# Router by token tile, one softmax of nine rows, and the embedding product behind the experts

## The diff under test

The second half of W_out's columns is taken tile by tile, with both halves of the contraction of a tile close together; turns of finished tiles stand between. The second norm multiplies by the gain alone ahead of the turn; its inverse root is applied to the logits, and by ScalarE to the rows that are stored for the gathers. The logits are made with tokens on partitions, one tile at a time, from a joint [hi | lo] router weight, and are not turned. Group and expert softmaxes become one softmax over nine rows of eight (the group row and the eight experts' rows), with the best and second best of all nine rows; the group's one-hot then masks. Both choices are handled by joint instructions, ranks use fp32r operands, and the shares of the two experts are worked out behind the loop. The embedding product moves behind the last expert, where it is kept in SBUF. The third norm's inverse root becomes the scale of the sigmoid. Some ScalarE tables are loaded by a one-element activation, and the last tile's output is scaled by two engines and stored in two halves. Weight loads of the first four experts are issued in another order. Nothing in the expert step changes.

```diff
+            sp.wait_ge(mg_ok, ND)
+            load_down(3, 3)
+
+            def rows_out(t):
+                sp.wait_ge(hn_ok, t + 1)
+                sp.dma_start(m_dram[P * t:P * (t + 1), :], hn[:, t]).then_inc(hn_out, 16)
+
+            rows_out(0)
             sp.wait_ge(w_mm, 2 * NT)
             load_gate_up(1, 1)
+            for t in range(1, NT):
+                rows_out(t)
             load_gate_up(2, 2)
-            sp.wait_ge(lg_mm, 1)
+            load_down(2, 2)
+            sp.wait_ge(lg_mm, NT)
             load_gate_up(3, 3)
-            sp.wait_ge(tab_mm, 2)
-            load_down(2, 2)
-            sp.wait_ge(pp_mm, 2 * NT)
-            load_down(3, 3)
...
+            sp.wait_ge(gu_mm, NE)
+            sp.dma_start(gplb[:], g_ple[0:1, :].to_broadcast([P, D])).then_inc(gplb_in, 16)
+            sp.wait_ge(y_mm, NE - 1)
+            sp.dma_start(psb[:], p[0, 0].rearrange("(t p) d -> p t d", p=P)).then_inc(p_in, 16)
+            sp.wait_ge(y_mm, NE)
+            sp.dma_start(wpp[:], w_ple_proj[0].rearrange("(k p) n -> p k n", p=P)).then_inc(wpp_in, 16)
...
-            sp.wait_ge(pp_out, 16 * NT)
-            sp.wait_ge(y_mm, NE)
-            for t in range(NT):
-                sp.dma_start(pp[:, t], pp_dram[P * t:P * (t + 1), :]).then_inc(p_in, 16)
...
+            def m_top(t):
                 for half in range(2):
                     act.wait_ge(m_mm, 2 * t + half + 1)
                     act.activation(m_hi[:, 4 * half:4 * half + 4, P * t:P * (t + 1)],
                                    bank[MB[2 * t + half]][:].rearrange("p (k s) -> p k s", k=4), ACT.Copy)\
                         .then_inc(op_top, 1)
 
+            def second_root(t):
+                act.wait_ge(h_ok, t + 1)
+                row_root(h[:, t], trash2[:], NT + t, t, h_root)
+
+            def rows_scaled(t):
+                act.wait_ge(rms_ok, t + 1)
+                act.activation(hn[:, t], hn[:, t], ACT.Copy, scale=rstd[:, NT + t:NT + t + 1]).then_inc(hn_ok, 1)
+
+            second_root(0)
+            second_root(1)
+            m_top(0)
+            m_top(1)
+            second_root(2)
+            rows_scaled(0)
+            rows_scaled(1)
+            m_top(2)
+            m_top(3)
+            second_root(3)
+            rows_scaled(2)
+            rows_scaled(3)
+            act.activation(trash_e[:], eps[:], ACT.Exp)
...
-            for s in range(2):
-                act.wait_ge(rt_sub, s + 1)
-                act.activation(r8[1 + s][:], r8[1 + s][:], ACT.Exp).then_inc(rt_exp, 1)
-                gate_up_top(1, 1, s)
-            for g in range(8):
-                pp_copy(g)
-            act.wait_ge(pp_sb, 2 * NT)
-            for t in range(NT):
-                act.dma_start(pp_dram[P * t:P * (t + 1), :], pp[:, t]).then_inc(pp_out, 16)
+            act.wait_ge(rt_sub, 1)
+            act.activation(prob[:], prob[:], ACT.Exp).then_inc(rt_exp, 1)
+            act.wait_ge(lg_mm, NT)
+            for u in range(2):
+                act.wait_ge(gu_in[u], 32)
+                for kh in range(2):
+                    gate_up_top(u, u, kh)
...
+            def third_square(t):
                 act.wait_ge(h2_ok, t + 1)
-                row_root(h[:, t], trash3[:], 2 * NT + t, t, h2_root)
+                act.activation(fin[:, t], h[:, t], ACT.Square, scale=float(D) ** -0.5,
+                               accum_out=stat[:, 2 * NT + t:2 * NT + t + 1]).then_inc(h2_root, 1)
...
+            act.wait_ge(rms_ok, NT + 1)
             for t in range(NT):
                 for half in range(2):
                     act.wait_ge(g_mm, 2 * t + half + 1)
                     act.activation(sgt[:, t, 512 * half:512 * (half + 1)], bank[4 + 2 * (t % 2) + half][:],
-                                   ACT.Sigmoid).then_inc(g_sb, 1)
-                    if half == 0 and t + 1 < NT:
+                                   ACT.Sigmoid, scale=rstd[:, 2 * NT + t:2 * NT + t + 1]).then_inc(g_sb, 1)
...
+            def second_gain(t):
+                dve.wait_ge(w_mm, NT + t + 1)
+                hs = h[:, t, 512:D]
+                dve.tensor_tensor(hs, hs, bank[t][:], ALU.add).then_inc(h_ok, 1)
+                dve.wait_ge(w_sb, NT)
+                dve.wait_ge(h_ok, t + 1)
+                dve.tensor_tensor(hn[:, t], h[:, t], gmb[:], ALU.mult).then_inc(hg_ok, 1)
+
+            def second_inverse(t):
                 dve.wait_ge(h_root, 2 * t + 2)
-                inv_rms(NT + t)
-                dve.wait_ge(gmb_in, 16)
-                dve.scalar_tensor_tensor(hn[:, t], h[:, t], rstd[:, NT + t:NT + t + 1], gmb[:], ALU.mult, ALU.mult)\
-                    .then_inc(hn_ok, 1)
-
-
-            dve.wait_ge(x_again, 16)
-            for g in range(2 * NT):
-                t, half = g % NT, g // NT
-                dve.wait_ge(w_mm, g + 1)
-                hs = h[:, t, 512 * half:512 * (half + 1)]
-                ins = dve.tensor_tensor(hs, hs, bank[(4 + g) % 8][:], ALU.add)
-                if half == 0:
-                    ins.then_inc(w_sb, 1)
-                else:
-                    ins.then_inc(h_ok, 1)
-                if g == 0:
-                    unit_left(U_W + 3)
-                if t and half:
-                    second_norm(t - 1)
-            second_norm(NT - 1)
-            dve.wait_ge(op_top, WR_SPLIT)
-            dve.tensor_tensor(wr_lo[:], wr[:], wr_hi[:].bitcast(F32), ALU.subtract).then_inc(op_rest, 1)
-            for t in range(NT):
+                inv_rms(NT + t, 1, rms_ok, t + 1)
...
+            second_gain(0)
+            second_gain(1)
+            second_inverse(0)
+            second_inverse(1)
+            second_gain(2)
+            m_rest(0)
+            m_rest(1)
+            second_inverse(2)
+            second_gain(3)
+            m_rest(2)
+            m_rest(3)
+            second_inverse(3)
...
+            for a in range(2):
+                dve.wait_ge(lg_mm, 2 * a + 2)
+                two = bank[4 + a][:, 0:4 * RW].rearrange("p (t w) -> p t w", t=2)
+                link(dve.tensor_copy(score[:, 2 * a:2 * a + 2].rearrange(flat), two[:, :, RW:2 * RW]))
+                link(dve.tensor_tensor(lg[:, 2 * a:2 * a + 2].rearrange(flat), two[:, :, 0:RW],
+                                       score[:, 2 * a:2 * a + 2].rearrange(flat), ALU.add))
+            link(dve.tensor_tensor(lg[:].rearrange(flat), lg[:].rearrange(flat),
+                                   rstd[:, NT:2 * NT].unsqueeze(2).to_broadcast([P, NT, RW]), ALU.mult))
+            link(dve.tensor_reduce(of_rows(top9), all9(lg), AX_X, ALU.max))
+            dve.tensor_tensor(all9(prob), all9(lg), bc9(top9), ALU.subtract).then_inc(rt_sub, 1)
+            dve.wait_ge(rt_exp, 1)
+            link(dve.tensor_reduce(of_rows(den9), all9(prob), AX_X, ALU.add))
+            link(dve.reciprocal(of_rows(den9), of_rows(den9)))
+            link(dve.tensor_tensor(all9(prob), all9(prob), bc9(den9), ALU.mult))
+            link(dve.tensor_tensor(score[:].rearrange(flat), prob[:].rearrange(flat),
+                                   bias[:].rearrange("p r e -> p (r e)").unsqueeze(1).to_broadcast([P, NT, RW]), ALU.add))
+            first_max(oh[0])
+            link(dve.scalar_tensor_tensor(all9(score), all9(oh[0]), MASKED, all9(score), ALU.mult, ALU.add))
+            first_max(oh[1])
+
+            def experts(k):
+                return oh[k][:, :, 1:NGRP + 1]
+
+            group = oh[0][:, :, 0].unsqueeze(3).to_broadcast([P, NT, NGRP, EPG])
+            link(dve.tensor_tensor(both[:], experts(0), experts(1), ALU.add))
+            dve.tensor_tensor(sel[:, 0:NT].rearrange("p t (g e) -> p t g e", g=NGRP), both[:], group, ALU.mult)\
+                .then_inc(sel_ok, 1)
...
+            gate_up_rest(0, 0, 0)
+            extra_blocks()
...
+            add_first(0)
+            add_second(0)
             dve.wait_ge(gplb_in, 16)
-            third_norm(0)
+            third_gain(0)
+            add_first(1)
             third_rest(0)
-            third_norm(1)
-            add_experts(2)
-            third_norm(2)
-            add_experts(3)
-            third_norm(3)
-            dve.wait_ge(p_in, 16 + 16 * NT)
+            add_second(1)
+            third_gain(1)
+            add_first(2)
+            add_second(2)
+            third_gain(2)
+            add_first(3)
+            add_second(3)
+            third_rest(1)
+            third_gain(3)
+            dve.wait_ge(h2_root, NT + 1)
+            inv_rms(2 * NT, NT, rms_ok, NT + 1)
+            dve.wait_ge(pp_sb, 8)
...
+                    link(dve.tensor_tensor(fin[:, t], h[:, t], gfin[:], ALU.mult))
+                    dve.wait_ge(h3_root, 2 * NT)
+                    inv_rms(t, 1, rms_ok, NT + 2)
+                    dve.tensor_scalar(fin[:, t, 0:512], fin[:, t, 0:512], rstd[:, t:t + 1], None, ALU.mult)\
+                        .then_inc(fin_ok, 1)
...
-            token_tiles(U_W, 2, mg_hi, mg_lo, w_bank, w_mm)
-
-
-            for t in range(NT):
-
-                pe.wait_ge(hn_ok, t + 1)
```

(156 more changed lines are left out.)

341 lines of the change are left out of this document (159 added, 182 removed).

## The program it belongs to

```python
h = h + merged @ w_out[i]
m = rmsnorm(h, g_moe[i]).reshape(B * S, D)
# hierarchical_route: softmax over 8 groups, best of g_prob + b_rg; softmax over that group's
# 8 experts, best two of e_prob + b_re; weights = g_w * e_sel / sum(e_sel)
ids, wts = hierarchical_route(m, w_router_g[i], b_router_g[i], w_router_e[i], b_router_e[i])
# 64 experts: y = (silu(x @ w_gate[e]) * (x @ w_up[e])) @ w_down[e], weighted and added
h = h + moe_dispatch(m, ids, wts, w_e_gate[i], w_e_up[i], w_e_down[i]).reshape(B, S, D)
n3 = rmsnorm(h, g_ple[i])
h = h + jax.nn.sigmoid(n3 @ w_ple_gate[i]) * (p[i] @ w_ple_proj[i])
return rmsnorm(h, g_final)
```

## Baseline

| what | value |
|---|---|
| median of 3 runs | 1275.89 us (1275.47 to 1277.06) |
| time of the profiled execution | 1277.49 us |
| its span in the profile | 1275.7 us |
| PE busy | 1180.1 us, 93% |
| VectorE (DVE) busy | 856.2 us, 67% |
| ScalarE (ACT) busy | 753.7 us, 59% |
| GpSimd (POOL) busy | 464.1 us, 36% |
| mean granted clock of TensorE | 0.965 of full speed |

### Its profile

The page is one execution under the profiler, slowest core; times in us unless marked ns, Lnnn a source line. Parts: engine busy times, 40 slices in busy tenths (PEclk is TensorE's granted clock), DMA queues, the critical chain, the costliest instruction groups (busy, mean ns, idle before and its releaser), DMA issues.

```text
span 1275.7 us, 15666 instructions
## 1 busy us (share of the span) xinstructions
PE 1180.1 (93%) x5612; PEld 920.7 (72%) x5612; DVE 856.2 (67%) x1020; ACT 753.7 (59%) x899; POOL 464.1 (36%) x305
## 2 busy tenths in 40 slices
PE   2978999999999999996699999999999999999286
PEld 1766768888888888883477777777777777777175
DVE  4487662233332624346699999999999999999564
ACT  4234563213332322235299999989998999899434
POOL 1002000000000401100168877887788777874000
PEclk9998999999999999998699999999999999999688
DMA  9000221222233243616489999999999999997511
GB/s 354 26 1 1 99 67 66 95 89 90 91 98 99 67 150 98 242 49 262 147 326 382 382 387 384 377 379 392 380 393 384 381 386 388 388 387 301 195 55 50
DMA packets 91177, 283.53 MB, mean 222 GB/s; under 512 B 17409, under 2 KB 51201, under 8 KB 65409
## 3 DMA queue, kind: packets, MB, share of 16 engines
q1 hardware_dynamic: 71536, 263.73, 53.9%
q10 hardware_dynamic: 9200, 10.83, 2.5%
q0 software_dynamic: 10400, 8.42, 2.3%
HBM read 285.29 MB, written 23.33 MB: 242 GB/s over the span
## 4 chain that ended last, share of the span: by engine, by line
PE 86%; DVE 8%; ACT 3%; issue 1%; ACTq 1%; DMA 1%; SPq 0%; POOL 0%; POOLq 0%; DVEq 0%
PE bank L1573 18%; PE bank L1575 17%; PE bank L1574 17%; PE bank L1889 10%; PE bank L1893 9%; PE bank L1880 5%; PE bank L1901 4%; PE bank L1667 1%; PE bank L1698 1%; PE bank L1567 1%; PE bank L1791 1%; DMA y<-y_rows 1%; PE bank L1690 1%; ACTq L646 1%; DVE gu_lo L1345 1%
## 5 line engine op out<-in xcount | busy, mean ns | idle before, releaser
L1345 DVE TENSOR_TENSOR gu_lo<-gu,gu_hi 128x2048 fp32r<-128x2048 f32 x130 | 292.2, 2288 | 36.6 <-ACT gu_hi L899 36.5
L899 ACT ACTIVATE gu_hi<-gu 128x2048 fp32r<-128x2048 f32 x130 | 241.8, 1910 | 0.1
L1205 DVE TENSOR_TENSOR unit_lo<-unit_raw,unit_hi 128x2048 fp32r<-128x2048 f32 (+1 forms) x36 | 80.3, 2231 | 152.9 <-ACT unit_hi L796 152.8
L580 POOL DMA_INDIRECT xg<-m_rows,idx_x x65 | 132.2, 2033 | 72.5 <-PE bank L1880 69.1
L1351 DVE TENSOR_TENSOR dn_lo<-dn,dn_hi 128x2048 fp32r<-128x2048 f32 x65 | 148.3, 2282 | 1.1 <-ACT dn_hi L934 1.1
L1889 PE MATMUL bank<-gu_hi,xs 128*128 128x512 f32 x520 | 137.5, 407 | 4.7 <-issue 3.5
L796 ACT ACTIVATE unit_hi<-unit_raw 128x2048 fp32r<-128x2048 f32 (+1 forms) x36 | 65.5, 1820 | 127.7 <-PE bank L1575 117.3
L1893 PE MATMUL bank<-gu_lo,xs 128*128 128x512 f32 x520 | 128.7, 390 | 0.0
L588 POOL COPY idx_y<-tabs 64x1 int32 (+1 forms) x65 | 124.3, 1912 | 0.0
L934 ACT ACTIVATE dn_hi<-dn 128x2048 fp32r<-128x2048 f32 x65 | 124.1, 1909 | 0.0
L574 POOL COPY idx_x<-toks 64x1 int32 (+1 forms) x65 | 106.2, 1634 | 25.5 <-DVE toks L1417 25.4
(11 more groups left out here) (320 smaller groups left out, 2312.6 us busy)
## 6 DMA issues: line engine op xcount, KB each, us to landing
gu<-in_w_e_gate_dram SPq DMA_DIRECT2D x65, 1024.0 KB, 8.5
gu<-in_w_e_up_dram SPq DMA_DIRECT2D x65, 1024.0 KB, 11.7
dn<-in_w_e_down_dram SPq DMA_DIRECT2D x65, 1024.0 KB, 7.1
unit_raw<-in_w_in_dram SPq DMA_DIRECT2D x20, 1024.0 KB, 5.1
unit_raw<-in_w_gproj_dram SPq DMA_DIRECT2D x8, 768.0 KB, 4.3
unit_raw<-in_w_mla_o_dram SPq DMA_DIRECT2D x4, 1024.0 KB, 4.7
unit_raw<-in_w_out_dram SPq DMA_DIRECT2D x4, 1024.0 KB, 5.0
wpg<-in_w_ple_gate_dram SPq DMA_DIRECT2D x4, 1024.0 KB, 13.6
```

The lines of the kernel that those rows point to most:

```text
L580: pool.indirect_dma_start(out=xg[b][0:CAP, :], out_offset=None, in_=m_dram[:, :], in_offset=bass.IndirectOffsetOnAxis(ap=idx_x[b][:], axis=0),
L899: act.activation(gu_hi[b][:, :, c].rearrange("p r k n -> p r (k n)"), gu[u][:, :, c].rearrange("p r k n -> p r (k n)"), ACT.Copy).then_inc ...
L1345: dve.tensor_tensor(*(m[:, :, c].rearrange("p r k n -> p r (k n)") for m in (gu_lo[u], gu[u])), gu_hi[u % 2][:, :, c].rearrange("p r k n - ...
```

## On the chip

The edit saved 2.5% of the run time.

| | before | after |
|---|---|---|
| median | 1275.69 us (1275.47 to 1277.06, 4 runs) | 1244.13 us (1242.68 to 1244.55, 4 runs) |
| ratio to before | 1 | 0.9748, 95% interval 0.9732 to 0.9765 |
| span of the profiled execution | 1275.7 us | 1242.8 us |
| PE busy | 1180.1 us, 93% | 1169.1 us, 94% |
| mean granted clock | 0.965 | 0.974 |

The account below looks back on a forecast made before the run. PE was taken to set the loop's 8.5 us step, with savings only in the stretches around it: 1275.9 - 18 (ahead) - 8 (behind) is about 1250 us, range 1238 to 1260.

Parts of the forecast that it names:

- The loop passes on what is saved ahead of it: Expert loop: untouched, PE sets its 8.5 us step, so time saved before or after it should reach the end.
- The stated way to a slower kernel: Expert loop: shifted loads and gathers lengthen each of 64 steps by 0.6 us, ending about 1288 us; slower given 0.03.
- From the last residual add to the logits: Ahead of the loop: some 20 us instead of 32.5, less about 3 us for a later last add; 10 us saved.
- One softmax of nine rows: Ahead of the loop, logits to choice: one Exp instead of two, table loaded early; 9.5 instead of 12.4 us.
- From the choice to the first expert: Ahead of the loop: fp32r ranks, fewer VectorE operations, no pp copies ahead of the rows; 15 instead of 19.2 us.
- The first experts: Start of the expert loop: about 1 us more saved, counted in the 18 us.
- The embedding product fits into the gap: Behind the last expert: 17.0 us of PE goes where PE idles, about 1190 to 1204.6, and about fits.
- The first gate product: Behind the loop: a later first tile takes back 1 us of the saving.
- The gate stage: Behind the loop: next tile's rest came only at 1228.1; with gain alone ahead of the turn, about 7 us saved.
- The tail: Last sigmoid at 1265.8 to the end, 9.9 us: loses about 2 us by early table load and split last store.
- The rival at the end: Behind the last expert: warm PE clock; without the embedding product, first tile's gate product some 4 us longer; no chance given.

## Review

### Why the prediction was right, and where its steps were not

The main cause: the kernel lost 31.6 us (1275.69 to 1244.13 us, ratio 0.9748, interval 0.9732 to 0.9765) because PE waits less on chains of small work at two places around the expert loop. In the profiled executions the first of these, from the last residual add to the first experts, gave 17.1 us and the second, from the last expert to the output, 15.8 us. The prediction was 26 us, 18 and 8. The direction, both places and the first sum were right; the second sum was half of what came, and several terms were sized wrong. That the first sum came out near is in part luck: 3 us too little at the logits and 3 us too much at the first experts cancel.

- **The loop passes on what is saved ahead of it.** Right. Its step stayed 8.5 us; the third expert's product came 16.9 us earlier and the end of the loop 17.1 us. The stated way to a slower kernel, a longer step through shifted loads, did not happen.

- **From the last residual add to the logits: 10 us forecast, 13.0 measured.** The prediction took the add at 564.8 us for the last one. It was tile 0's; the last was tile 3's, at 573.0. The stretch was 24.4 us and not 32.5; it fell to 9.6, and the last add came 1.9 us later and not 3. The reason given, that the new order lets norm and turn of early tiles run under the product, was not the one that counted: with the old order put back the kernel took 1244.66 us against 1244.13, and its first expert started only 0.9 us later. What counted stood behind the last tile. Before, ScalarE issued four stores and then copied all four tiles, the rest (lo part) of all eight half tiles took 4.9 us, the logits 7.3 us with PE at half clock at first, and then came a turn and a wait of VectorE behind the rest of a weight. Moving only this weight rest and the four stores out of the way in the kernel before took up the logits 4.6 us earlier, counted from the last add, and made it 4.8 us faster (ratio 0.9963, 0.9950 to 0.9975). What is left of the 14.8 us by which this stretch became shorter fits the logits made by tile and no longer turned, as the prediction had it in part; no run took that part alone.

- **The root moved to the logits.** The prediction names the gain alone ahead of the turn only behind the experts, and has no term for the root here. It brought nothing and cost about 1 us: with the root back ahead of the turn the changed kernel took 1241.73 us, 2.4 us less in the medians (the ratio intervals overlap), and 1.1 us of that show at the first expert. PE made the logits of tiles 0 and 1 while the last root was computed, so hardly anything waited for the root. The other part lies in the first experts and varies with the moment at which the clock rises.

- **One softmax of nine rows: 3 us forecast, 1.3 measured.** From the logits to the choice it takes 11.1 us instead of 12.4. One round to ScalarE and one table load fell away, but the 288-element operations that replace 32-element ones take 0.47 us each instead of 0.20. The forecast of 9.5 us undersized them.

- **From the choice to the first expert: 4.2 us forecast, 4.6 measured.** Right: 2.8 us in ranks and tables, 1.8 us behind them. With only the embedding product moved, the first expert came 4.2 us earlier too, since PE then has no embedding product and ScalarE no copies and stores ahead of the first rows. These gains are not to be added: each clears a different engine out of the same wait.

- **The first experts: 1 us saved forecast, 2.0 us lost.** The granted clock is 0.50 from 590 to 610 us and PE starts cold; the first product took 3.78 + 2.95 us and the second began with 3.61, where before it was 3.75 + 2.12 and then 2.12. It varies: in two kernels that differ from the changed one only behind the experts, the first expert's product to the third's took 17.7 and 17.8 us and not 19.9, so up to 2 us of this loss is chance of the execution.

- **The embedding product fits into the gap.** Right: 13.9 us of PE from 1170.7 to 1184.6 (17.0 before, when a part of it ran at a lower clock), and the turn of tile 0 at 1185.2 waited 0.7 us for VectorE and not for PE.

- **The first gate product: 1 us later forecast, 7.5 us earlier measured. This is the term that failed.** The prediction read the add at 1204.6 as the first of the expert rows. It was tile 1's; tile 0's had started at 1199.6, and its norm stood behind tile 1's rows and a root. Making tile 0's gain right behind its own adds, without a root, brought it 5.5 us forward, counted from the last expert's result. With the adds of tile 1 put back ahead of this gain the changed kernel took 1248.11 us, 4.0 us more, and the gain came 2.9 us later: that much of the 5.5 is order. The other 2.6 stand in the same trace: 0.8 are the root between tile 1's adds and the gain, and 1.8 are tile 1's rows, which were there 13.3 us after the last result instead of 15.2. Before, the load of the third norm's gain (512 KB) stood in SyncE's queue between the rows of the two tiles:

```profile
1195.58 0.43 SPq L492 DMA_DIRECT2D gplb<-in_g_ple_dram  x1
```

  In the changed kernel it is issued at 1153.4 us, ahead of the last experts' end. No run moved this load alone, so its 1.8 us are read from the traces and not shown by an experiment. The last down product gave 1.4 us at full clock, and the step from gain to product 0.6, which is the clock too: with the embedding product left out it was back at 4.8 us.

- **The gate stage: 7 us forecast, 6.5 measured.** Right in size, but the prediction put it all down to the next tile's rest, which came at 1228.1 us. The trace of before shows that PE's wait for it was 2.7 us, and the rest of the gain is clock: half clock at the start (the first ten matmuls take 4.3 instead of 2.5 us) and again behind that wait (about 1.7 us). All three are gone, and the stage takes 46.6 instead of 53.1 us. With the embedding product left out it takes 48.0, so 1.4 us come from the PE that it keeps warm. How much of the wait is the third norm's root in the sigmoid and how much the order of VectorE was not separated.

- **The tail: 2 us forecast, 1.8 measured**, 8.1 instead of 9.9. The load of the Sqrt table (1.28 us) now starts beside VectorE's last product and sum and ends as they do. What the store in two halves gave was not separated.

The rival at the end, that a warm PE made the gain, is true for 2 us of it: without the embedding product in the gap the same stretch took 65.8 instead of 63.8 us. The 2 MB that are no longer read back are not among the causes: with the embedding product moved and the old order kept, the second tile's rows were added 15.3 us after the last result, against 15.2.

### What to carry to other kernels

Before a sum is made of a row of the chain, find out which tile it belongs to; both marks that were misread here, the residual add at 564.8 us and the expert rows at 1204.6, were another tile's than thought, and one of them hid the largest missed term. Where several small chains lead to one point, ask what the waiting engine does meanwhile: work moved off the path under a busy PE (the interleaved product, the root) was worth 1 us or cost as much, while clearing two queues of work that could come later was worth 4.8 us without taking any away. And see that an in-order engine brings the first tile all the way to its consumer before it takes up the next; one tile's adds ahead of another's gain cost 4.0 us.

### What the chip showed beyond what was expected

A short wait of PE can cost more than its length. Windows of the kernel before, around the wait of 2.7 us in the gate stage (stretch, its length, busy us of PE, PEld, DVE, ACT, POOL, granted clock, DMA share, GB/s):

```profile
1228.00:1230.00 2.00, 0.64 (x3) 0.56 (x4) 1.97 (x5) 0.03 (x1) 0.00 (x0) 1.00 0.00 0
1230.00:1232.00 2.00, 2.00 (x7) 1.54 (x6) 0.63 (x1) 1.32 (x3) 0.00 (x0) 0.62 0.00 0
1232.00:1234.00 2.00, 2.00 (x6) 1.60 (x5) 0.47 (x3) 1.97 (x3) 0.00 (x0) 0.53 0.03 8
```

PE takes up work again at 1229.36 us, and the clock falls to its lower level (1.2 GHz) only a microsecond later: eight matmuls follow one another at 0.43 us instead of 0.23, some 3.4 us in all, which costs about 1.7 us on top of the wait. A window's 0.62 or 0.53 is a mean over both levels; in the idle gap of the kernel before and at its end, from 1195 to 1215 us, it reads 0.50 throughout. The Trainium skill, TensorE: Matmul & The Clock Gate, section "What's actually happening", has just these two levels and calls the lower one the default that activity releases; this trace agrees with 0.50 and 1.00.

The wait of 2.0 us in the kernel with only the embedding product moved, at the same place, was not followed by a lower clock: its matmuls kept 1.00 from 1224 to 1230 us. So a wait near this length is charged in one kernel and not in another.

A table load of ScalarE took 1.28 us each time, and the activation followed it at once (the load at 1235.39 and the activation at 1236.68 us, in the tail of the changed kernel). The Trainium skill, ScalarE: Activation LUTs, section "What ACT_TABLE_LOAD costs", has 1283 ns for the load, which agrees, and 1380 ns of drain with it, about 2.66 us for a switch; no such gap lies here on either side of the load, as the activation ahead of it ended at 1235.38 us.
